# Weights of the second feed-forward product by casting and accumulating DMAs

## The diff under test

For the units of `w_fc2` that have a slot of the ring WH/WL (by `low_list`, the units 0 to 29 of 32), the load into RAW is dropped. GpSimd issues two DMAs for each instead: one from HBM straight into WH, casting `float32` to `float32r`, and, after ScalarE has written the negated high part into WL, one that loads the same unit from HBM again and adds it onto WL. VectorE's subtraction for these units is gone; ScalarE's copy RAW to WH becomes a copy WH to WL with scale -1. TensorE waits for the second DMA's semaphore. GpSimd issues in the order high 0, high 1, low 0, high 2, low 1, high 3, low 2, and so on, and the high part of unit j+4 still waits until TensorE has read unit j. The units 30 and 31 stay on the old way.

```diff
--- before.py
+++ after.py
@@ -109,6 +109,19 @@
 SLOT, BEFORE, PFIRST = slot_list()
 
 
+def low_list():
+
+    out, seen = {}, {}
+    for s, i in enumerate(GEMM):
+        if UNITS[i][0] == "w_fc2" and SLOT[s] < NS:
+            seen[SLOT[s]] = seen.get(SLOT[s], 0) + 16
+            out[s] = seen[SLOT[s]]
+    return out
+
+
+ADDED = low_list()
+
+
 def product_half(m):
     return (PFIRST[0] + m) % (2 * NS)
 
@@ -122,7 +135,13 @@
 
 
     slots, before, counts, last, seen, ring = [], [], [], {}, {}, 0
+    direct = {GEMM[s] for s in ADDED}
     for i in range(len(UNITS)):
+        if i in direct:
+            slots.append(None)
+            counts.append(None)
+            before.append(None)
+            continue
         if NR <= i < NR + NX:
             slot = i
         else:
@@ -480,6 +499,8 @@
         gate = Count(sem("s_gate"))
         hidden_high = Count(sem("s_hidden_high"))
         normed = Count(sem("s_normed"))
+        s_cast = [sem(f"s_cast{i}") for i in range(NS)]
+        s_added = [sem(f"s_added{i}") for i in range(NS)]
         wfree, zfree = {}, {}
 
         def ready(stage, p, k):
@@ -490,6 +511,13 @@
 
         def landed(i):
             return s_raw[RSLOT[i]], RCOUNT[i]
+
+        def weights(s):
+
+            if s in ADDED:
+                return s_added[SLOT[s]], ADDED[s]
+            return taken.sem, taken.of(GEMM[s])
+
 
 
         def sync_program(e):
@@ -514,7 +542,8 @@
             e.dma_start(MSK[:, :], a["msk"]).then_inc(s_msk, 16)
             e.dma_start(DMASK, a["cst"][:, C_D:C_N]).then_inc(s_d, 16)
             for i in range(25, len(UNITS)):
-                load(i)
+                if RSLOT[i] is not None:
+                    load(i)
 
                 if UNITS[i][0:2] == ("w_in", 10):
                     e.wait_ge(hlo.sem, hlo.of("in", 7))
@@ -562,7 +591,7 @@
             def next_unit():
                 s = p.unit
                 p.unit += 1
-                e.wait_ge(taken.sem, taken.of(GEMM[s]))
+                e.wait_ge(*weights(s))
                 return s, *place(s)
 
             def transposed(stage, q):
@@ -1272,7 +1301,7 @@
                 while p.lo < min(end, len(GEMM)):
                     s, i = p.lo, GEMM[p.lo]
                     p.lo += 1
-                    if SLOT[s] is None:
+                    if SLOT[s] is None or s in ADDED:
                         continue
                     hi, lo = place(s)
                     e.wait_ge(whi.sem, whi.of(s))
@@ -2208,6 +2237,11 @@
                     s, i = p.hi, GEMM[p.hi]
                     p.hi += 1
                     if SLOT[s] is None:
+                        continue
+                    if s in ADDED:
+                        e.wait_ge(s_cast[SLOT[s]], ADDED[s])
+                        e.activation(place(s)[1], place(s)[0].bitcast(F32), ACT.Copy, scale=-1.0).then_inc(
+                            whi.sem, whi(s))
                         continue
                     e.wait_ge(*landed(i))
                     if BEFORE[s] is not None:
@@ -2874,6 +2908,27 @@
                 normed.sem, normed("final"))
 
 
+        def pool_program(e):
+            def high(s):
+                name, n, _ = UNITS[GEMM[s]]
+                if BEFORE[s] is not None:
+                    e.wait_ge(*wfree[BEFORE[s]])
+                e.dma_start(out=place(s)[0], in_=a[name][n]).then_inc(s_cast[SLOT[s]], 16)
+
+            def low(s):
+                name, n, _ = UNITS[GEMM[s]]
+                e.wait_ge(whi.sem, whi.of(s))
+                e.dma_start(out=place(s)[1], in_=a[name][n], accum_op=ALU.add).then_inc(s_added[SLOT[s]], 16)
+
+            units = list(ADDED)
+            high(units[0])
+            high(units[1])
+            for j, s in enumerate(units):
+                low(s)
+                if j + 2 < len(units):
+                    high(units[j + 2])
+
+
         for program in (tensor_program, vector_program, scalar_program):
             program(Nothing())
         for c in (read, taken, zlo, hlo, tdone, plow, zdone, scaled, own, whi, zhi, hhi, phigh,
@@ -2893,6 +2948,10 @@
         @block.vector
         def _(e):
             vector_program(e)
+
+        @block.gpsimd
+        def _(e):
+            pool_program(e)
 
         @block.scalar
         def _(e):
```

## The computation

```python
h = rms_norm(x, g_pre_mlp[layer]) * (1.0 + scale2) + shift2
f = jnp.square(jax.nn.relu(h @ w_fc1[layer])) @ w_fc2[layer]
x = x + gate2 * rms_norm(f, g_post_mlp[layer])
```

## Where the time went without the edit

| What | Value |
|---|---|
| median of 3 runs | 1418.52 us (1418.33 to 1418.89) |
| the profiled execution, its own time | 1419.24 us |
| its span | 1417.4 us |
| PE busy, share of the span | 1401.6 us, 99% |
| DVE busy | 948.4 us, 67% |
| ACT busy | 606.8 us, 43% |
| POOL busy | 0.2 us |
| share of PE in the chain that ended last | 96% |
| HBM read | 154.48 MB, 110 GB/s over the span |

### Its profile

One profiled execution on the slowest core, in us unless ns is written; L12 is line 12 of the kernel. 1 busy time (PEld: TensorE's weight loads), 2 busy tenths in 40 slices (PEclk: granted clock), 3 DMA queues, 4 the chain that ended last, 5 costly groups with the idle time before them and its releaser, 6 DMA issues.

```text
span 1417.4 us, 21825 instructions
## 1 busy us (share of the span) xinstructions
PE 1401.6 (99%) x8618; PEld 1195.4 (84%) x8618; DVE 948.4 (67%) x1886; ACT 606.8 (43%) x1176; POOL 0.2 (0%) x4
## 2 busy tenths in 40 slices
PE   8999989999999999999999999999999999999998
PEld 7888878999998888888888888888888888888886
DVE  7887777789963335756466535422788889888645
ACT  6423345555542324542332333433445545556441
POOL 0000000000000000000000000000000000000000
PEclk9999999999999999999999999999999999999999
DMA  9656453233332324022332233132222222221221
GB/s 352 221 186 251 156 198 116 75 106 119 104 120 92 102 92 161 31 104 90 104 104 74 94 116 134 60 104 89 75 91 74 91 76 75 76 75 61 76 75 60
DMA packets 43734, 157.99 MB, mean 111 GB/s; under 512 B 4849, under 2 KB 5233, under 8 KB 43633
## 3 DMA queue, kind: packets, MB, share of 16 engines
q1 hardware_dynamic: 43344, 156.39, 32.4%
q10 hardware_dynamic: 288, 0.21, 0.0%
HBM read 154.48 MB, written 2.10 MB: 110 GB/s over the span
## 4 chain that ended last, share of the span: by engine, by line
PE 96%; DVE 2%; DMA 1%; issue 0%; ACT 0%; SPq 0%; DVEq 0%; ACTq 0%
PE PS L584 27%; PE PS L586 27%; PE PS L585 27%; PE PS L925 3%; PE PS L927 3%; PE PS L926 3%; PE PS L1056 1%; PE PS L580 1%; PE PS L1060 1%; PE PS L1048 1%; PE PS L988 1%; DMA RAW<-in_ada 1%; PE PS L1069 0%; DMA X<-in_x 0%; PE PS L1041 0%
## 5 line engine op out<-in xcount | busy, mean ns | idle before, releaser
L584 PE MATMUL PS<-HH,WH 128*128 128x512 f32 (+1 forms) x880 | 340.6, 387 | 0.0
L586 PE MATMUL PS<-HH,WL 128*128 128x512 f32 (+1 forms) x880 | 336.1, 382 | 0.0
L585 PE MATMUL PS<-HL,WH 128*128 128x512 f32 (+1 forms) x880 | 336.0, 382 | 0.0
L2217 ACT ACTIVATE WH<-RAW 128x1024 fp32r<-128x1024 f32 x192 | 202.3, 1057 | 188.1 <-PE PS L586 129.5
L1279 DVE TENSOR_TENSOR WL<-RAW,WH 128x1024 fp32r<-128x1024 f32 x192 | 233.3, 1220 | 67.0 <-ACT WH L2217 66.7
L586 PEld LDWEIGHTS PS<-HH,WL 128*128 128x128 f32 x880 | 165.5, 188 | 32.7
L584 PEld LDWEIGHTS PS<-HH,WH 128*128 128x128 f32 x880 | 165.6, 188 | 31.9
L585 PEld LDWEIGHTS PS<-HL,WH 128*128 128x128 f32 x880 | 165.6, 188 | 30.4
L584 PE MATMUL PS<-WH,ZH 128*128 128x512 f32 x400 | 156.3, 391 | 3.9 <-DVE Z L1593 2.1
L585 PE MATMUL PS<-WL,ZH 128*128 128x512 f32 x400 | 155.7, 389 | 0.0
L586 PE MATMUL PS<-WH,ZL 128*128 128x512 f32 x400 | 155.7, 389 | 0.0
(11 more groups left out here) (322 smaller groups left out, 2348.0 us busy)
## 6 DMA issues: line engine op xcount, KB each, us to landing
RAW<-in_w_fc SPq DMA_DIRECT2D x64, 512.0 KB, 3.3
RAW<-in_hgrn_in SPq DMA_DIRECT2D x64, 512.0 KB, 3.2
RAW<-in_ada SPq DMA_DIRECT2D x44, 512.0 KB, 4.5
RAW<-in_pool_in SPq DMA_DIRECT2D x40, 512.0 KB, 3.3
RAW<-in_w_in SPq DMA_DIRECT2D x26, 512.0 KB, 4.8
RAW<-in_pool_out SPq DMA_DIRECT2D x16, 512.0 KB, 3.3
RAW<-in_hgrn_out SPq DMA_DIRECT2D x16, 512.0 KB, 3.2
RAW<-in_w_out SPq DMA_DIRECT2D x8, 512.0 KB, 4.5
```

The costliest lines, as they stand in the source:

```text
L584: e.matmul(out, wh, xh, start=first, stop=False)
L585: e.matmul(out, wh, xl, start=False, stop=False)
L586: return e.matmul(out, wl, xh, start=False, stop=last)
L2217: e.activation(place(s)[0], raw(i), ACT.Copy).then_inc(whi.sem, whi(s))
```

## A guess before measuring

The prediction took TensorE to set the time where the change acts. It added a 3.7 us stall at unit 0 to 1418.5, giving 1422.2, said as 1422.0 us, with a range of 1418.0 to 1438.0.

## Measured

Run time went up by 1.0%.

The changed kernel takes 1433.02 us, the median of 4 runs (1429.88 to 1435.83), against 1418.7 us before: the ratio is 1.0100, with a 95% interval of 1.0079 to 1.0122. That is 14.3 us slower. The profiled execution is the shortest of the four, 1429.88 us with a span of 1428.1 us, so its trace shows 10.7 us of the loss (1428.1 - 1417.4).

What follows compares the result with a forecast made beforehand.

Steps and rivals of the forecast that it cites:

- Neither the subtractions nor the loads taken away are on the path: Where the change acts: removing VectorE's 30 subtractions and one ring of loads is worth nothing by itself; TensorE sets the time.
- In the steady stage two transfers and a negation fit, even if the accumulation takes twice as long: Steady stage: two transfers at 3.3 us and a negation of 1.0 us fit in 16 us, even with accumulation doubled.
- the accumulation moves twice the bytes: Second DMA: it also reads its target, so an estimated 6.6 us, plus 1 us of issue.
- A slot comes free about three units, 16 us, ahead of its use: Steady stage: time between a free slot and its use, about three units or 16 us, at 5.4 us per unit.
- TensorE stalls 3.7 us at unit 0: Stage's start: unit 0's low part lands at 416.6 us, TensorE wants it at 412.9, so it stalls 3.7 us.
- no wait follows at unit 1: Stage's start: unit 1, negated by about 412.4 us, should follow inside the stalled schedule.
- The software DMAs cost what the loads of now do: Strongest way to no slowdown: at unit 0 the low part lands at 411.2 us, before 412.9; time stays 1418.5 us.
- The way to much worse is an accumulation above 9 us: Whole stage: an accumulation above 9 us would make every unit late and the kernel much slower.

## Afterwards

### Why the kernel got slower, and where the prediction held and failed

The main cause: a weight unit (128 rows of `w_fc2`, 512 KB) now becomes ready in three serial steps after its slot in WH and WL is free: a DMA that casts it into WH, ScalarE's negation into WL, and a DMA that adds the unit onto WL. For unit 29, the last one that takes this way, that was 11.9 us in the trace (cast 4.6, negation 1.1, accumulation 5.4, the rest issue). Before, ScalarE's copy and VectorE's subtraction took 2.3 us (1.05 + 1.22) of a unit already loaded. The last six units of this product are used differently: TensorE runs only the first token tile of each, 6 matmuls or 1.4 us, before it wants the next one. Unit j+4 takes the slot of unit j, so the time between free slot and use shrinks from 16.3 us for unit 26 to 12.2, 8.2 and 3 x 1.36 = 4.1 us for the units 27, 28 and 29. From the issue of the cast to the landing of the addition these three took 14.0, 13.1 and 11.6 us, and TensorE waited for each. The old way fits in 4.1 us, the new one doesn't. With units 26 to 29 alone put back, the kernel took 1422.17 us and not 1433.02, so 10.9 of the 14.3 us are there. The rest is at the stage's start: with units 0 to 3 and 26 to 29 put back the loss is gone (1418.43 us).

Point by point:

- "Neither the subtractions nor the loads taken away are on the path": right. TensorE issued 178 matmuls in 40 us before and after, and with the change kept for units 4 to 25 only, the kernel took 1418.43 us against 1418.83.
- "In the steady stage two transfers and a negation fit, even if the accumulation takes twice as long": right for the middle. The accumulation did take about twice a plain load (7.1 us against 3.3), the DMA share rose from 0.27 to 0.92, and TensorE did not wait. But the room was smaller than "fit" says: from the cast's issue to the landing of the addition the units 4 to 25 took 12.7 to 14.8 us of their 16 us. And the reason given, that the accumulation moves twice the bytes, is not seen: the profile counts 173.73 MB with the addition and without it; it is the busy time of the DMA engines that grows.
- "A slot comes free about three units, 16 us, ahead of its use": this is the step that failed. It holds for units used whole, 5.4 us each, and was carried over to all 30. At the end of the stage the same three units last 4.1 us. The prediction had no term for the tail, which is the largest part of the loss: 8.1 us in the trace of the shortest run, and 10.2 us in the medians when only the first four units are put back (1429.0 against 1418.83).
- "TensorE stalls 3.7 us at unit 0": right in mechanism, too large in size. The trace shows a wait of 2.3 us and a start 2.55 us late. The slot was free at 403.7 us and the cast landed at 408.8, where I had said 407.9; from the end of the negation to the landing of the accumulation it was 5.5 us, where I had said 7.6. With only this end left, the timed loss is 3.3 us (1422.17 - 1418.83), close to the 3.7, but not by the stall alone: in the trace of that kernel a wait of 2.2 us was followed by 1.6 us lost at the lower clock, for which the sum had no term. That no wait follows at unit 1 was right.
- "The software DMAs cost what the loads of now do" (the way to no loss): wrong. At unit 0 the cast took 4.7 us and the accumulation 5.3 us, against 3.3 us for a load before.
- "The way to much worse is an accumulation above 9 us": wrong. In the stage it stayed at 5.3 to 8.8 us and the kernel still lost four times the stall that I summed. Nothing needed to get out of hand; the tail was tight by its order of use.
- The predicted 1422.0 us is about what the kernel takes when the units 26 to 29 are put back (1422.17 us), and that in part by luck, as said of unit 0. The measured 1433.02 us lies inside the range of 1418.0 to 1438.0 only because the range left room for another cause, a slow accumulation.

On how far the cause is shared: when the second DMA wrote without adding, the kernel took 1425.2 us. So the addition accounts for 7.8 us in the medians (3.7 us between the two traces), partly by its own length (5.4 against 4.0 us at unit 29), partly by the queue it makes for the casts beside it (4.6 against 3.8 us; DMA share 0.91 against 0.59 from 440 to 540 us, at the same 192 to 195 GB/s). The other 6.4 us come from two GpSimd transfers with the negation between them at plain speed: 9.7 us at unit 29, which the room of 4.1 us cannot hold either, and a start of unit 0 that is still 1.1 us late (414.04 against 412.93). With the cast alone and the subtraction back on VectorE, even one transfer was too long: 1422.45 us, with a wait of 2.5 us at unit 29.

The Trainium skill, in "DMA: Bandwidth & Descriptors", section "Anatomy of one DMA — SWDGE (gpsimd) path", fits the time of one DMA issued from GpSimd as 2.0 us plus its bytes over 436 GB/s. That gives an estimate of 3.2 us for 512 KB. The casts here took 3.5 us in the median with the cast alone and 3.8 us beside plain second DMAs, which is near it, and 4.9 us beside accumulating ones; the accumulating DMAs took 7.1 us. With the page's figure for both transfers the chain would be, as an estimate, 3.2 + 1.1 + 3.2 = 7.5 us and would still exceed 4.1 us.

What stays open: the runs of the full change spread over 6 us (1429.88 to 1435.83), those before over 0.7 us (1418.33 to 1419.05). The profiled execution, the shortest, shows 10.7 us of the 14.3 us; no longer one was profiled, so where the last 3.6 us lie is not shown. The clock is one candidate: after waits of nearly the same length it fell in some traces and not in others, and it cost 1.6 us in each of the two where it outlasted the wait. The mean granted clock of the longest run is also the lowest (0.991 at 1435.83 us, 0.994 at 1429.88 us), but the two between do not follow that order (0.993 at 1432.64, 0.995 at 1433.4 us). In the same way the variant with the cast alone lost 3.6 us in the median, of which its trace shows 2.5 us as a wait at clock 1.00; its four runs at 1423.4 to 1423.8 us had a mean clock of 0.995 to 0.996, its four at 1421.2 to 1421.4 us one of 0.996 to 0.999.

### What to carry to other kernels

Before a preparation step is replaced by a longer but "off the path" chain, find for every buffer the time between its release and its next use, at the ends of the stage above all: a loop that keeps its last operands and walks them tile by tile asks for them several times faster than the steady loop does (here every 1.4 us and not every 5.4 us). A new path can be used for the middle units only, at no cost, as units 4 to 25 showed (1418.43 against 1418.83 us), but where TensorE sets the pace it gains nothing either. Taking work from an engine that isn't the limit (VectorE, 67% busy over the span and hardly waited for in this stage) brought nothing here, and the longer chain cost time at both ends of the stage.

### What the runs showed of the hardware

- An accumulating DMA of 512 KB from HBM onto SBUF took 7.1 us in the median, against 4.9 us for the cast beside it and 4.5 us for the same DMA without the addition. It raised the busy share of the 16 DMA engines from 0.59 to 0.91 at the same bytes. GpSimd was busy 0.88 us for the issue of one, 0.53 us for that of a plain one.
- DMA queues 90% busy for 100 us did not slow TensorE's matmuls: 443 recorded in 100 us with the two DMAs, with and without the addition alike.
- The granted clock can fall after a short stop of TensorE, and the length of the stop alone does not decide it. In the full change it stayed at 1.00 after a stop of 2.3 us at unit 0; after one of 2.2 us that ended at 560.7 us it fell within 1 us of the restart and was 0.50 in every window of 1 us from 562 to 568 us. With the last four units put back, the stop of 2.2 us at unit 0 was followed by a clock of 0.50 from 416 to 418 us. With the cast alone, the stop of 2.5 us at unit 29 left it at 1.00. What decides it is not shown.
- Where the low clock outlasted the wait, it cost 1.6 us by itself: at unit 0 with the last four units put back, and at unit 29 with the first four put back.
